# Tables loaded in two parts, and x multiplied by its inverse root ahead of the modulation

## What was changed

The two tables are loaded in two parts each. The first part of the constants is `ident` and `ones` (256 columns, 128 KB), that of the vectors all but the 1024 columns of `c_re` and `c_im` (426 columns, 213 KB). The rest (1088 KB and 512 KB) is issued between panels 19 and 20. The first projection on TensorE, and VectorE's work behind it, wait for the rest of the constants; the second block's factors wait for that of the vectors. For the first norm, VectorE multiplies x by the inverse root behind the S5 factors, which stand between the two rounds, and behind the second round h is a tensor_scalar in place (times gain, plus shift) where it was a scalar_tensor_tensor without the shift. ScalarE's rounding and VectorE's rest are then those without a shift, one instruction a tile for all 512 tokens.

```diff
--- before.py
+++ after.py
@@ -67,6 +67,7 @@
 GATES = ((2, 8, 15), (5, 10, 16))
 MIXES = ((1, 2, 9, 15), (2, 4, 10, 16))
 HI_SLOTS = 4
+LATE_PANEL = 20
 
 F32 = mybir.dt.float32
 F32R = mybir.dt.float32r
@@ -674,12 +675,13 @@
                     if i == 0:
                         s5_polar(act)
 
-            def vector(dve):
+            def vector(dve, normalized):
                 s5_angles(dve)
                 for i, n in enumerate(MOD_FIRST):
                     mod_use(dve, i, 0, n, 7)
                     if i == 0:
                         s5_factors(dve)
+                        normalized(dve)
             return Stage(tensor, scalar, vector, None)
 
         def load_x(eng):
@@ -717,6 +719,15 @@
                                                    ALU.subtract)
                 return ins
             return vector, scalar, rest
+
+        def modulated_in_place(l, spans):
+
+            def vector(dve, m, x, h, inverse):
+                for t0, n, c in spans:
+                    ins = dve.tensor_scalar(h[:, m, t0:t0 + n], h[:, m, t0:t0 + n], gains[l][:, m, c:c + 1], mods[l][:, m, c:c + 1],
+                                            ALU.mult, ALU.add)
+                return ins
+            return (vector, *scaled_by(None)[1:])
 
         def norm(T, x, h, split, scale, at, add=None, between=Stage(), midway=None):
 
@@ -758,6 +769,11 @@
                     if m == 2 and midway is not None:
                         midway(act)
 
+            def normalized(dve):
+                for m in range(KD):
+                    ins = dve.tensor_tensor(h[:, m, :], x[:, m, :], inverse, ALU.mult)
+                steps["dve"](ins)
+
             def vector(dve):
                 step = steps["dve"]
                 if add is not None:
@@ -773,7 +789,7 @@
                 dve.wait_ge(rooted, r0 + 1)
                 step(dve.reciprocal(inverse, root))
                 if between.vector is not None:
-                    between.vector(dve)
+                    between.vector(dve, normalized)
                 if not halves:
                     for m in range(KD):
                         scale[0](dve, m, x, h, inverse).then_inc(split_done, 1)
@@ -900,6 +916,8 @@
 
             def front_tensor(pe):
                 prior.tensor(pe)
+                if l == 0:
+                    pe.wait_ge(constants_loaded, 32)
                 for k in range(KD):
                     pe.wait_ge(h_ready[0], h_ready[1] + k + 1)
                     for i in range(4):
@@ -937,6 +955,8 @@
 
             def front_vector(dve):
                 prior.vector(dve)
+                if l == 0:
+                    dve.wait_ge(constants_loaded, 32)
                 dve.wait_ge(front_filled, ff0 + 4)
                 rotate_keys(dve, ps[:, 4, :])
                 dve.wait_ge(lat_rooted, lr0 + 1)
@@ -1787,7 +1807,7 @@
 
         S5_TABLES = {m: [s5_tables(m)] for m in range(KD - 3)}
         S5_TABLES[KD - 3], S5_TABLES[KD - 2] = [s5_tables(KD - 3), s5_tables(KD - 2)], [s5_tables(KD - 1)]
-        next_norm = norm(TOK, xT, hT, h_split, modulated_by(0, spans), 0, between=first_modulation(),
+        next_norm = norm(TOK, xT, hT, h_split, modulated_in_place(0, spans), 0, between=first_modulation(),
                          midway=lambda act: rounding.before(act, "mod", most=2))
         for l in range(DEPTH):
             next_norm = trunk(l, *next_norm)
@@ -1912,6 +1932,7 @@
 
             def c_factors(dve):
                 step = steps["dve"]
+                dve.wait_ge(vectors_loaded, 32)
                 w = lambda v: wide(v, 32)
                 half = lambda a, j: a.rearrange("p a t -> p (a t)")[:, 512 * j:512 * j + 512].rearrange("p (i c) -> p i c", c=32)
                 dve.tensor_scalar(rest_of_mu, vec("mu"), -1.0, 1.0, ALU.mult, ALU.add).then_inc(mu_done, 1)
@@ -2747,9 +2768,15 @@
         def _(sp):
             sp.dma_start(c_sb, c_in.rearrange("p (k c) -> p k c", c=2)).then_inc(c_loaded, 16)
             sp.dma_start(x_sb[:, :], x_in).then_inc(x_loaded, 16)
-            sp.dma_start(const_sb[:, :], constants).then_inc(constants_loaded, 16)
-            sp.dma_start(vec_sb[:, :], vectors).then_inc(vectors_loaded, 16)
+            first_const, first_vec = const_at["head_ones"][0], vec_at["c_re"][0]
+            sp.dma_start(const_sb[:, 0:first_const], constants[:, 0:first_const]).then_inc(constants_loaded, 16)
+            sp.dma_start(vec_sb[:, 0:first_vec], vectors[:, 0:first_vec]).then_inc(vectors_loaded, 16)
             for i in range(n_panels):
+                if i == LATE_PANEL:
+                    sp.wait_ge(constants_loaded, 16)
+                    sp.wait_ge(vectors_loaded, 16)
+                    sp.dma_start(const_sb[:, first_const:], constants[:, first_const:]).then_inc(constants_loaded, 16)
+                    sp.dma_start(vec_sb[:, first_vec:], vectors[:, first_vec:]).then_inc(vectors_loaded, 16)
                 if i >= SLOTS:
                     sp.wait_ge(panel_used, i - SLOTS + 1)
                 n = PANEL * P
```

## The program it belongs to

```python
def rmsnorm(x, g):
    xf = x.astype(jnp.float32)
    y = xf * lax.rsqrt(jnp.mean(xf * xf, axis=-1, keepdims=True) + NORM_EPS)
    return (y * g.astype(jnp.float32)).astype(x.dtype)
...
        mod = silu_c @ mod_w[l] + mod_b[l]
        mod_c = silu_cc @ mod_w[l] + mod_b[l]
...
    shift, scale, gate = jnp.split(mod[:, None, :], 3, axis=-1)
    shift_c, scale_c, gate_c = jnp.split(mod_c[None, None, :], 3, axis=-1)
    z = split_columns((rmsnorm(x, pre_g) * (1 + scale) + shift) @ w_in)
    zc = split_columns((rmsnorm(xc, pre_g) * (1 + scale_c) + shift_c) @ w_in)
```

## Baseline

| | |
|---|---|
| median time | 1503.46 us |
| profiled execution | 1505.41 us, span 1503.6 us |
| TensorE matmul busy | 1369.2 us (91%) |
| VectorE, ScalarE, GpSimd busy | 54%, 40%, 42% |
| granted TensorE clock, 27.4 to 32.4 us | 0.50 |
| granted TensorE clock, 43.4 to 54.2 us | 0.50 |
| DMA, 27.4 to 32.4 us | 416 GB/s |
| DMA, 32.4 to 40.6 us | 377 GB/s |
| DMA, 40.6 to 43.4 us | 293 GB/s |
| DMA, 43.4 to 49.0 us | 102 GB/s |
| TensorE busy, 60 to 80 us | 20.0 of 20 us |
| TensorE busy, 80 to 100 us | 19.3 of 20 us |

### Profiler output for the unedited kernel

The page is one execution under the profiler, slowest core; times in us unless marked ns, Lnnn a source line. Parts: engine busy times, 40 slices in busy tenths (PEclk is TensorE's granted clock), DMA queues, the critical chain, the costliest instruction groups (busy, mean ns, idle before and its releaser), DMA issues.

```text
span 1503.6 us, 23692 instructions
## 1 busy us (share of the span) xinstructions
PE 1369.2 (91%) x9952; PEld 1141.2 (76%) x9952; DVE 816.8 (54%) x1207; ACT 597.2 (40%) x961; POOL 625.6 (42%) x444
## 2 busy tenths in 40 slices
PE   5799999999899999688898899979999879799997
PEld 1564588787777788375887889868888668799996
DVE  2546513462434341756597457566866444698812
ACT  3535322353422324445334554635210123555543
POOL 0520044443403644060886659700000004499994
PEclk9799999999999999799999999999999998999998
DMA  8332223233324433030433334424222124355552
GB/s 339 120 140 98 101 97 98 98 99 127 113 69 169 141 98 98 28 112 29 127 126 127 99 115 156 166 93 134 98 86 86 44 85 131 104 181 186 183 184 85
DMA packets 48552, 179.14 MB, mean 119 GB/s; under 512 B 5312, under 2 KB 6336, under 8 KB 48064
## 3 DMA queue, kind: packets, MB, share of 16 engines
q1 hardware_dynamic: 46128, 167.17, 33.4%
q10 hardware_dynamic: 2320, 10.49, 1.9%
HBM read 176.58 MB, written 1.05 MB: 118 GB/s over the span
## 4 chain that ended last, share of the span: by engine, by line
PE 77%; DVE 10%; ACT 6%; DMA 3%; issue 2%; POOL 2%; SPq 0%; DVEq 0%; ACTq 0%
PE ps L378 25%; PE ps L374 17%; PE ps L375 17%; PE ps L376 17%; DMA panels<-weights 2%; PE ps L1050 1%; POOL panels_r L418 1%; ACT panels_hi L408 1%; DVE work L1388 1%; DMA const_sb<-constants 1%; DVE work_r L1391 1%; POOL panels_r L419 1%; DVE work L854 1%; DVE work L1437 1%; PE ps L548 0%
## 5 line engine op out<-in xcount | busy, mean ns | idle before, releaser
L418 POOL TENSOR_TENSOR panels_r<-panels,panels_hi 128x512 fp32r<-128x512 f32 x220 | 320.4, 1456 | 858.3 <-ACT panels_hi L408 856.7
L375 PE MATMUL ps<-h_sb_r,panels_hi 128*128 128x256 f32 (+1 forms) x1136 | 374.6, 330 | 0.0
L408 ACT ACTIVATE panels_hi<-panels 128x1024 fp32r<-128x1024 f32 x220 | 231.5, 1057 | 292.2 <-PE ps L376 191.3
L419 POOL TENSOR_TENSOR panels_r<-panels,panels_hi 128x512 fp32r<-128x512 f32 x220 | 317.3, 1442 | 0.0
L374 PE MATMUL ps<-hi_sb_r,panels_hi 128*128 128x512 f32 (+1 forms) x784 | 280.1, 357 | 26.1 <-DVE h_sb_r L716 14.0
L376 PE MATMUL ps<-hi_sb_r,panels_r 128*128 128x512 f32 (+1 forms) x784 | 274.0, 349 | 0.0
L375 PEld LDWEIGHTS ps<-h_sb_r,panels_hi 128*128 128x128 f32 x1136 | 222.6, 196 | 18.0 <-issue 1.0
L374 PEld LDWEIGHTS ps<-hi_sb_r,panels_hi 128*128 128x128 f32 x784 | 154.1, 197 | 50.7 <-DVE h_sb_r L716 15.3
L374 PE MATMUL ps<-work_r,panels_hi 128*128 128x256 f32 (+1 forms) x560 | 177.5, 317 | 11.3 <-POOL panels_r L419 6.2
L375 PE MATMUL ps<-work_r,panels_hi 128*128 128x256 f32 (+1 forms) x560 | 176.1, 314 | 0.0
L376 PE MATMUL ps<-work_r,panels_r 128*128 128x256 f32 (+1 forms) x560 | 176.0, 314 | 0.0
(11 more groups left out here) (334 smaller groups left out, 1874.7 us busy)
## 6 DMA issues: line engine op xcount, KB each, us to landing
panels<-weights SPq DMA_DIRECT2D x309, 512.0 KB, 3.5
x_sb<-weights ACTq DMA_DIRECT2D x8, 1024.0 KB, 4.9
x_sb<-x_in SPq DMA_DIRECT2D x1, 2048.0 KB, 8.2
x_sb<-x_in ACTq DMA_DIRECT2D x1, 2048.0 KB, 10.2
const_sb<-constants SPq DMA_DIRECT2D x1, 1216.0 KB, 10.7
out<-x_sb SPq DMA_DIRECT2D x2, 512.0 KB, 2.9
vec_sb<-vectors SPq DMA_DIRECT2D x1, 725.0 KB, 12.0
small<-c_in SPq DMA_DIRECT2D x1, 8.0 KB, 1.6
```

What stands on the lines that cost most here:

```text
L375: pe.matmul(o, lhsT.hi, rhs.lo, start=False, stop=False)
L408: act.activation(panels_hi[:, m:m + PANEL * P], panels[:, n:n + PANEL * P], ACT.Copy).then_inc(panel_rounded, 1)
L418: pool.tensor_tensor(panels_r[:, at:at + half], panels[:, at:at + half], panels_hi[:, m:m + half], ALU.subtract)
L419: pool.tensor_tensor(panels_r[:, at + half:at + 2 * half], panels[:, at + half:at + 2 * half], panels_hi[:, m + half:m + 2 * half], ALU.su ...
```

## On the chip

The edit hardly moved the run time (-0.25%).

The changed kernel took 1502.20 us (median of 20 executions); the kernel before, timed again beside it, took 1506.33 us. The ratio is 0.9975 (95% interval 0.9967 to 0.9984): 3.8 us faster, 2.4 to 5.0 by the interval. The profiled execution took 1501.88 us, its span is 1500.0 us.

What follows compares the result with a forecast made beforehand. Until about 49 us the kernel was taken as bound by what it must fetch before the first projection. Two terms of -2.4 us each summed to -4.8 us, giving 1498.7 us, range 1496.9 to 1500.9.

Steps and rivals of the forecast that it cites:

- First term: First norm: with 1.6 MB of tables no longer ahead, ones products start at about 10.0 us, 2.4 us earlier; panels follow.
- the panels would not hold TensorE back: Behind the first ones products: the six panels land about 4 us earlier, so they do not hold the stream back.
- The late rest of the tables: Issued ahead of panel 20, landing at 43 to 44.3 us, near TensorE's start (44.1); may take back a few tenths.
- The strongest rival: Before the first projection: late constants land behind queued panels only at about 49 us, giving 1503.5 us; within 0.2% had 0.11.
- Second term: Modulation vectors to projection: a 0.35 us tensor_scalar replaces a 0.43 to 1.16 us instruction; 3.1 us instead of 5.5, 2.4 less.
- The moved multiplications: VectorE ahead of the second round: eight multiplications by the inverse root, about 5.5 us, fit into 7.6 us idle.
- The clock behind the start: TensorE's halved clock (0.50 from 43.4 to 54.2 us), lasting longer after a shorter idle time, would cost up to 2 us.
- The shift did stay: Behind the first projection's start: TensorE is almost always busy, so the shift, -4.8 us in sum, stays.

## Review

### Why the prediction was wrong: the direction and the first cause held, the sizes did not

**The main cause of the gain.** The first norm's ones products (TensorE's products with a matrix of ones that sum the squares of x) no longer wait for a 1216 KB table, so they start at 10.46 us instead of 12.41, and the stream of weight panels, which can only be fetched as TensorE frees slots behind them, moves with them. With the tables alone split the kernel was 2.4 us faster (0.3 to 4.5 by the interval) and the first projection, TensorE's first large product, started 2.14 us earlier; with the norm alone changed the time can't be told from before (ratio 0.9996, interval 0.9983 to 1.0009). The whole change gave 3.8 us (2.4 to 5.0) where 4.8 were forecast.

**The time itself.** Forecast were 1498.7 us and a range of 1496.9 to 1500.9; measured were 1502.20, 3.5 us above the forecast and outside the range. The step that failed most here is what the sum started from: a median of three executions, 1503.46 us. Over 20 executions the kernel before has a median of 1506.33, from 1503.05 to 1509.97. That is 2.9 of the 3.5 us; the other 0.6 is that the medians lie 4.13 us apart and not 4.76. A range of 4 us in all had no room for such a start. On the ratio the forecast, -0.32%, lies just inside the interval of -0.16 to -0.33%. That the whole came so near is partly luck: at the start of the projection the two terms of the sum had brought 2.32 us and not 4.8.

**First term: the earlier ones products, forecast -2.4 us.** The start came 1.95 us earlier, not 2.4: x landed 0.2 us later than in the trace before, and the first square released TensorE 0.78 us after it began, where I allowed for 0.5. What failed in this term is the length of the products, which the prediction took as unchanged. It rose from 9.24 to 9.92 us, so the products behind them began only 1.28 us earlier; over the four other runs with the early start and an idle TensorE it was 9.27 to 10.11 us, and 8.82 and 9.24 with the late one. On average the early start made them 0.6 us longer, and single runs differ by as much. With TensorE kept busy on zeros ahead of them the same products took 7.11 us. TensorE begins at half pace, one instruction each 0.86 us, and doubles it at 16.35 us (16.77 before): starting earlier lengthened the slow part, which gave back 0.7 of the 1.95 us. The granted clock in the record is 1.00 over that stretch in both traces, so the record did not show it; the spacing of the instructions does, 0.86 against 0.43 us, the ratio of the two levels of 1.2 and 2.4 GHz. The zeros in front showed it too, 0.85 us apart at first and 0.43 from 4.99 us. The Trainium skill, "TensorE: Matmul & The Clock Gate", Part 1 (The HAM clock gate), says that an idle array runs at 1.2 GHz by default and a busy one at 2.4. The spacing agrees with that, and so does the run with zeros. At the last modulation panel the shift was 1.70 us, against 2.4 forecast. The 0.4 us that came on top of the 1.28 are mostly the clock again: 21 products of the rounds took 2.19 us at a mean granted clock of 0.71, where before they took 2.71 at 0.50. That the panels would not hold TensorE back was right: from 17 to 20 us the DMA moved 10 GB/s in the changed kernel (407 before), its six slots of panels filled and waiting for TensorE.

**The late rest of the tables.** I feared that TensorE's wait for the late constants would take back a few tenths, with their landing at 43 to 44.3 us. Issued at 38.1 us, they landed at 45.7, later than forecast, but 0.9 us ahead of the projection. With that wait moved behind the projection's products alone, the stretch from the last modulation panel to the projection was 8.73 us against 8.78: they took nothing. They would have stood in the way of a faster norm: once GpSimd was held back, they landed at 46.03 and the projection started at 46.08. The strongest rival, a landing at 49 us, did not happen.

**Second term: the shorter form of the norm, forecast -2.4 us.** This is the term that was mis-sized most. The moved multiplications did fit into VectorE's idle time (4.90 us for eight, done 2.2 us early). But from the last modulation panel's products to the projection only 0.62 us were saved (9.40 to 8.78; 0.91 in the run with the norm alone, of which 0.3 came from a TensorE clock that was up again early). The step that failed is the wait beside GpSimd: the prediction priced the new tensor_scalar at 0.35 us, a mean of other places, and kept GpSimd "in the way" as a word without a number. While GpSimd subtracts, each tensor_scalar lasts as long as a GpSimd instruction: the four that come first took 1.30, 1.35, 1.35 and 0.40 us, together 4.17, where away from GpSimd they take 0.36 each. The 1.16 us that the prediction had for the old instruction was a mean over the same pattern, 1.43, 1.48, 1.48 and 0.47 us. With either instruction VectorE was done 0.1 to 0.7 us after GpSimd's second panel, in six of the eight traces; in the other two GpSimd was held back. So the 0.62 us are small pieces, by GpSimd's spans, which are rough: its four subtractions took 5.02 us instead of 5.29, VectorE ended 0.49 us behind them instead of 0.69, and from there to TensorE's start it was 0.69 us instead of 0.84. With GpSimd's second panel moved behind the first tile of h, the four took 2.27 us; with TensorE's wait for the late constants moved too, modulation vectors to projection took 3.10 us, the forecast length, against 4.91 in the changed kernel and 5.52 before. So a gain of this size was there to be had, but it stood behind GpSimd. The Trainium skill, "SBUF — State Buffer", section "SBUF: two separate sides", says that VectorE and GpSimd share one port pair under an exclusive lock, which the engine that starts first holds for the whole instruction, and names VectorE's instructions of a 2-port mode, and those with two SBUF inputs against a GpSimd instruction that reads SBUF. The traces agree that an instruction waits for a whole one of the other engine: the instruction of before, with two tensor inputs, took 4.64 us for four, and the new one with a single tensor input still 4.17. That the tensor_scalar ran in such a mode no run here shows.

**The clock behind the start.** I put up to 2 us of loss on a half clock that lasts longer after a shorter idle time. It was shorter in the changed kernel: from its start the projection ran at a granted clock of 0.50 for 3.75 us, against 5.48 before, and from the projection's start to the gate products (six products near 76 to 79 us) it was 29.19 us instead of 30.00, a gain of 0.81. Over all eight traces the stretch follows the half clock: 28.97 us with 3.34 us of it, 30.40 with 6.33, 0.47 us for each us at half clock, and no trace is off that line by more than 0.05. How long it lasts the change does not set: the longest and the shortest both occur with the shorter norm, and two runs whose projection began at 46.06 and 46.08 us had 3.34 and 4.63. So this is chance from run to run, not something the change buys; I count it in neither cause.

**What holds.** Terms by trace: -1.70 us to the last panel, -0.62 for the norm, -0.81 by chance, together -3.13 at the gate products near 76 us. The shift did stay behind that point (-2.96 near 181 us). Beyond, one pair of traces can't say it: between 184 and 994 us identical work differed by 2.4 us, and back by 2.7 later. Averaged over the five traces with the early start and an idle TensorE, the last modulation panel's products begin at 37.54 us, over the two with the late start at 39.13; with the 0.62 for the norm that makes 2.2 us. The executions give 3.8, with 2.4 as the lower end of the interval. The difference of 1.6 us to the middle value is little more than the interval allows for; whether it is chance or a later part of the kernel stays open.

### What to carry to other kernels

Look first at the chain's first tens of microseconds for a small operand inside a large transfer: here 128 KB that the first products need, inside 1216 KB of which the rest is first used at 73.53 us, 61 us later. Price an instruction beside the engine that will work beside it, from a place where both do, and look at its instructions one by one: here 1.30 to 1.35 us each, as long as one of GpSimd's, against 0.36. And before counting on a faster step, ask which engine and which transfer end next behind it; here two more gates (GpSimd, then the late table) stood within 1.8 us. A step that starts earlier on an idle TensorE may give part of that back by running slow for longer. And put a forecast of a few us on more than three executions: the kernel before spread over 7 us.

### What the runs showed of the hardware

- Six products of zeros ahead of the first real ones (7.13 us of work while x was under way) shortened those from 9.92 to 7.11 us; the projection began 3.33 us earlier and the span of the one trace fell by 4.4 us (about 3.2 by the executions). The granted clock read 1.00 in either case; the spacing of weight loads (0.86, then 0.43 us) was the sign to go by.
- In all eight traces TensorE had no work for 4.7 to 7.1 us ahead of the projection, the granted clock was 0.50 when it began, and it stayed there for 3.34 to 6.33 us; each us of it cost 0.47 us by the gate products.
- VectorE's wait for GpSimd moves between instructions with little change in sum: VectorE's last instruction of the modulation vectors and the four tensor_scalars took 1.07 + 4.17 us in the changed kernel and 0.17 + 5.06 in two other runs, in which TensorE's turning products had run at full clock and GpSimd began just behind the start of the former.
- The slowing goes both ways: beside VectorE's old instruction, with two tensor inputs, GpSimd's subtractions took 1.44 us each, beside the new one 1.30 (spans of GpSimd are rough).
- The kernel before spread from 1503.05 to 1509.97 us over 20 executions, while its first three lay within 0.45 us of each other.
